# Down projections of a feed-forward as seven block products in place of eight

## The diff under test

With the down tile laid out as four quarters (2 feature halves x 2 output halves), the 2 x 2 x 2 block products of a step become seven (the Winograd form of Strassen's scheme), each summed over all 16 steps in its own PSUM bank. Its operands are three of the tile's quarters and three of the token blocks as they are, and sums of quarters and of token blocks. GpSimd forms the four sums of quarters (eight additions of 256 columns) and the low part of one of them (two more); VectorE forms four sums of 128 x 128 token blocks and the low parts of the rest; ScalarE rounds the new high parts and now also copies the two up banks to SBUF, where VectorE sums them in one operation. Only bank 0 is left for most up blocks. After the last step the seven banks are combined into the four totals. The buffers lie where earlier stages had theirs. Cut to its core:

```diff
+        PRODUCTB = {1: 5, 2: 6, 4: 7, 3: 4, 5: 1, 6: 2, 7: 3}
@@ tensor
+            def quarter_products(j, *names):
+                m = downs[j]
+                wh, wl = (w.rearrange("p (k c) -> p k c", k=4) for w in parts(m))
+                sh, sl = (w.rearrange("p (k c) -> p k c", k=3) for w in sums_parts(j))
...
+                pair = {1: (ah[:, 0, 0, :], al[:, 0, 0, :], wh[:, 0, :], wl[:, 0, :]),
+                        2: (ah[:, 0, 1, :], al[:, 0, 1, :], wh[:, 1, :], wl[:, 1, :]),
+                        4: (ah[:, 1, 1, :], al[:, 1, 1, :], wh[:, 2, :], wl[:, 2, :]),
+                        3: (th_[:, 3, :], tl_[:, 3, :], wh[:, 3, :], wl[:, 3, :]),
+                        5: (th_[:, 1, :], tl_[:, 1, :], sh[:, 0, :], sl[:, 0, :]),
+                        6: (th_[:, 2, :], tl_[:, 2, :], sh[:, 1, :], sl[:, 1, :]),
+                        7: (th_[:, 0, :], tl_[:, 0, :], sh[:, 2, :], sl[:, 2, :])}
+                for n in names:
...
+                    e.matmul(o, high, w_high, start=j == 0, stop=False)
+                    e.matmul(o, high, w_low, start=False, stop=False)
+                    mm = e.matmul(o, low, w_high, start=False, stop=j == 15)
...
-                for j in range(16):
-                    b = 2 * (j % 2)
-                    if j:
-                        wide(tile_at[2, "up", j, 0], (b, b + 1), lp)
...
-                    free[b], free[b + 1] = ff_sum[2, j, 0], ff_sum[2, j, 1]
-                    if j:
-                        down(tile_at[2, "down", j - 1, 0], j - 1, False)
...
+                for j in range(1, 16):
+                    wide_block(ups[j], 0, up_bank(j, 0), lp)
+                    free[up_bank(j, 0)] = ff_low[2, j, 0]
+                    if j > 1:
+                        quarter_products(j - 2, 3, 5, 6, 7)
+                    wide_block(ups[j], 1, up_bank(j, 1), lp)
+                    free[up_bank(j, 1)] = ff_low[2, j, 1]
+                    quarter_products(j - 1, 1, 2, 4)
+                quarter_products(14, 3, 5, 6, 7)
+                quarter_products(15, 1, 2, 6, 7, 4, 5, 3)
@@ scalar
+                for j in range(16):
                     if j:
-                        ahead(2, "down", j - 1, 0)
+                        features_high(j - 1)
+                    evict(j, 0)
+                    if j > 1:
+                        quarters_high(j - 1)
+                    if j:
+                        sums_high(j - 1)
...
+                    evict(j, 1)
+                    if j < 14:
+                        split(ups[j + 2])
@@ vector
+                def sums_low(j):
+                    q.wait_ge(*sums_hi[j])
+                    high, low = sums_parts(j)
+                    e.tensor_tensor(low[:, 0:1024], sums_at[j % 2][:, 0:1024], high[:, 0:1024].bitcast(F32),
+                                    ALU.subtract).then_inc(*sums_lo(j))
...
+                    e.tensor_tensor(z, both[:, :, 0, :], both[:, :, 1, :], ALU.add).then_inc(*ff_sum(2, j))
...
+                    e.scalar_tensor_tensor(z, z, 0.0, z, ALU.max, ALU.mult).then_inc(*ff_glu(2, j))
...
+                    e.tensor_tensor(ts[:, 0:2, :], g[:, 0:2, :], g[:, 1:4:2, :], ALU.subtract).then_inc(*dve())
                     q.wait_ge(*q.prev)
+                    e.tensor_tensor(ts[:, 2, :], ts[:, 0, :], g[:, 3, :], ALU.add).then_inc(*dve())
+                    q.wait_ge(*q.prev)
+                    e.tensor_tensor(ts[:, 3, :], ts[:, 2, :], g[:, 2, :], ALU.subtract).then_inc(*tokens_sum(j))
                     q.wait_ge(*gh_done[m])
                     e.tensor_tensor(gl[:, j % 2, :, :], z, gh[:, j % 2, :, :].bitcast(F32), ALU.subtract).then_inc(*gl_done(m))
+                    q.wait_ge(*tokens_hi[j])
+                    e.tensor_tensor(tokens_low[j % 2], token_sums, tokens_high[j % 2].bitcast(F32),
+                                    ALU.subtract).then_inc(*tokens_lo(j))
...
+                    if 0 < j < 15:
+                        split(ups[j + 1])
+                    if j > 1:
+                        split(downs[j - 1])
                     if j:
-                        ahead(2, "down", j - 1, 0)
...
+                        sums_low(j - 1)
...
+                    hidden_and_sums(j)
@@ gpsimd
+            def weight_sums(j):
+                r, o = raw[:, downs[j] % RAW, :], sums_at[j % 2]
+                q.wait_ge(*landed(downs[j]))
+                if j >= 2:
+                    q.wait_ge(*sums_lo[j - 2])
+                    q.wait_ge(*sums_lo_g[j - 2])
...
+                pieces(o[:, 0:512], r[:, 1024:1536], r[:, 0:512], ALU.subtract).then_inc(*pool())
+                pieces(o[:, 1024:1536], r[:, 1536:2048], r[:, 1024:1536], ALU.add)
...
+                pieces(o[:, 512:1024], r[:, 1536:2048], o[:, 0:512], ALU.add).then_inc(*pool())
...
+                pieces(r[:, 1024:1536], o[:, 512:1024], r[:, 512:1024], ALU.subtract).then_inc(*summed_w(j))
...
+            for j in range(16):
+                if j < 15:
+                    weight_sums(j + 1)
+                sums_low(j)
```

More of the change, by code:

```diff
@@ L286, in program, with again, sums_parts @@
         ones = PT[:, 1, 0:128]
+        def again(name, at, cols, dt):
+            return nc.alloc_sbuf_tensor_at(name, [128, cols], dt, offset=at)[:, :]
+        fast_at = pq_at + 224
+        odd_high = again("odd_high", fast_at, 2048, F32R)
+        sums_at = [again(f"sums{i}", fast_at + 8192 + 6144 * i, 1536, F32) for i in range(2)]
+        shared_high = again("shared_high", fast_at + 20480, 1536, F32R)
+        shared_low = again("shared_low", fast_at + 26624, 1536, F32R)
+        odd_low = again("odd_low", fast_at + 32768, 2048, F32R)
+        token_sums = again("token_sums", fast_at + 40960, 512, F32)
+        tokens_high = [again("tokens_high", xn_at, 512, F32R), mg[:, 0, :, :].rearrange("p f q -> p (f q)")]
+        tokens_low = [again("tokens_low", xn_at + 2048, 512, F32R), mg[:, 1, :, :].rearrange("p f q -> p (f q)")]
+        def sums_parts(j):
+            if j == 15:
+                free_slot = split_slot(ups[14])
+                return whi[:, free_slot, 0:1536], wlo[:, free_slot, 0:1536]
+            return shared_high, shared_low
+        PRODUCTB = {1: 5, 2: 6, 4: 7, 3: 4, 5: 1, 6: 2, 7: 3}
+        total_at = {(0, 0): sums_at[0][:, 0:512], (1, 0): sums_at[1][:, 0:512], (1, 1): sums_at[1][:, 512:1024],
+                    (0, 1): sums_at[1][:, 1024:1536]}
         def merged_at(b):
@@ L388, in stacked @@
             return whi[:, split_slot(m), 0:1024].rearrange("p (k i c) -> p k i c", k=8, i=2)
+        ups = [tile_at[2, "up", j, 0] for j in range(16)]
+        downs = [tile_at[2, "down", j, 0] for j in range(16)]
+        last_out = tile_at[2, "out", 1, 1]
+        ODD_SLOT = 3
         def split_slot(m):
+            if m in ups:
+                return nth[ups[ups.index(m) % 2]] % SPL
+            if m in downs:
+                return ODD_SLOT if downs.index(m) % 2 else nth[last_out] % SPL
             return nth[m] % SPL
         def slot_before(m):
+            if m in ups[2:]:
+                return ups[ups.index(m) - 2]
+            if m in downs:
+                return downs[downs.index(m) - 2] if downs.index(m) > 1 else last_out
             return order[nth[m] - SPL] if nth[m] >= SPL else None
@@ L403, in parts @@
         def parts(m):
+            if split_slot(m) == ODD_SLOT:
+                return odd_high, odd_low
             return whi[:, split_slot(m), :], wlo[:, split_slot(m), :]
@@ L755, in wide, with wide_block @@
                     mm.then_inc(*(used(m) if j else half_used(m)))
+            def wide_block(m, i, bank, ready):
+                wh, wl = (w.rearrange("p (k c) -> p k c", k=8) for w in parts(m))
+                s, b = slice(128 * i, 128 * i + 128), PB[bank]
+                q.wait_ge(*hi[m])
+                bank_free(bank)
+                for k in range(7):
+                    q.wait_ge(*ready[k])
+                    e.matmul(b[:, :], wh[:, k, s], hb2[:, k, :, :].rearrange("p i q -> p (i q)"), start=k == 0, stop=False)
+                q.wait_ge(*ready[7])
+                q.wait_ge(*lo_of(m)[m])
+                for k in range(8):
+                    e.matmul(b[:, 0:L], wl[:, k, s], hh[:, k, :], start=False, stop=False)
+                mm = e.matmul(b[:, :], wh[:, 7, s], hb2[:, 7, :, :].rearrange("p i q -> p (i q)"), start=False, stop=True)
+                mm.then_inc(*(used(m) if i else half_used(m)))
@@ new lines, in quarter_products @@
+            def quarter_products(j, *names):
+                m = downs[j]
+                wh, wl = (w.rearrange("p (k c) -> p k c", k=4) for w in parts(m))
+                sh, sl = (w.rearrange("p (k c) -> p k c", k=3) for w in sums_parts(j))
+                ah, al = (g[:, j % 2, :, :].rearrange("p f (t q) -> p t f q", t=2) for g in (gh, gl))
+                th_, tl_ = (g[j % 2].rearrange("p (i q) -> p i q", i=4) for g in (tokens_high, tokens_low))
+                pair = {1: (ah[:, 0, 0, :], al[:, 0, 0, :], wh[:, 0, :], wl[:, 0, :]),
```

(183 more changed lines are left out.)

40 lines of the change are left out of this document (23 added, 17 removed).

## The computation

```python
        u = rms_norm(h, norm_mlp_pre[l])                                        # h: 256 tokens x 1024
        hid = jnp.square(jax.nn.relu(jnp.einsum("btd,df->btf", u, w_up[l])))    # 1024 -> 4096
        m = jnp.einsum("btf,fd->btd", hid, w_down[l])                           # 4096 -> 1024
        h = h + rms_norm(m, norm_mlp_post[l])
```

## The kernel as it stood

| | |
|---|---|
| time, median of 3 (lowest, highest) | 1020.5 us (1020.02, 1020.83) |
| span of the profiled execution | 1018.8 us |
| busy over the span: TensorE, VectorE, ScalarE, GpSimd | 99%, 74%, 55%, 23% |
| busy in 940 to 960 us, a stretch of this feed-forward | 20.00, 13.40, 7.16, 0.00 of 20 us |
| granted TensorE clock in that stretch | 1.00 |

### One profiled run, no edit

One profiled execution on the slowest core, in us unless ns is written; L12 is line 12 of the kernel. 1 busy time (PEld: TensorE's weight loads), 2 busy tenths in 40 slices (PEclk: granted clock), 3 DMA queues, 4 the chain that ended last, 5 costly groups with the idle time before them and its releaser, 6 DMA issues.

```text
span 1018.8 us, 14751 instructions
## 1 busy us (share of the span) xinstructions
PE 1010.3 (99%) x5688; PEld 851.1 (84%) x5688; DVE 758.5 (74%) x1208; ACT 556.8 (55%) x848; POOL 232.6 (23%) x322
## 2 busy tenths in 40 slices
PE   9999999999999999999999999999999999999997
PEld 6877788888888877788888888998888888888886
DVE  6997568788777887578787778888865457766665
ACT  6575566545556466656554556845544455334433
POOL 0572600000000272800000004019947620000000
PEclk9999999999999999999999999999999999999999
DMA  9641545555554351365554544553445556564541
GB/s 362 232 159 59 176 155 207 190 182 207 194 180 173 114 218 42 125 221 193 212 195 177 207 168 163 171 201 119 170 150 184 204 186 227 191 214 174 182 149 41
DMA packets 27894, 180.24 MB, mean 177 GB/s; under 512 B 3120, under 2 KB 3248, under 8 KB 7472
## 3 DMA queue, kind: packets, MB, share of 16 engines
q1 hardware_dynamic: 27824, 179.30, 49.5%
HBM read 178.24 MB, written 1.05 MB: 176 GB/s over the span
## 4 chain that ended last, share of the span: by engine, by line
PE 97%; DVE 1%; ACT 1%; DMA 0%; issue 0%; SPq 0%; DVEq 0%
PE pb L747 17%; PE pb L752 10%; PE pb L609 9%; PE pb L610 9%; PE pb L612 8%; PE pb L772 6%; PE pb L771 6%; PE pb L773 6%; PE pb L754 3%; PE pb L1017 2%; PE pb L970 2%; PE pb L673 1%; PE pb L672 1%; PE pb L674 1%; PE pb L709 1%; PE pb L985 1%
## 5 line engine op out<-in xcount | busy, mean ns | idle before, releaser
L1895 DVE TENSOR_TENSOR wlo<-raw,whi 128x2048 fp32r<-128x2048 f32 (+1 forms) x125 | 282.8, 2265 | 102.4 <-ACT whi L1374 102.2
L1374 ACT ACTIVATE whi<-raw 128x2048 fp32r<-128x2048 f32 x159 | 298.5, 1881 | 60.5 <-PE pb L612 34.6
L2772 POOL TENSOR_TENSOR wlo<-raw,whi 128x256 fp32r<-128x256 f32 x268 | 206.8, 810 | 318.9 <-ACT whi L1374 315.2
L747 PE MATMUL pb<-hb,whi 128*128 128x512 f32 x770 | 183.7, 389 | 0.0
L747 PEld LDWEIGHTS pb<-hb,whi 128*128 128x128 f32 x770 | 144.6, 188 | 30.4
L609 PE MATMUL pb<-whi,hb 128*128 128x512 f32 x336 | 134.2, 399 | 0.1
L610 PE MATMUL pb<-wlo,hb 128*128 128x512 f32 x336 | 130.9, 390 | 0.0
L612 PE MATMUL pb<-whi,hb 128*128 128x512 f32 x320 | 124.9, 390 | 0.0
L752 PEld LDWEIGHTS pb<-hb,wlo 128*128 128x128 f32 x880 | 112.8, 191 | 4.3
L752 PE MATMUL pb<-hb,wlo 128*128 128x256 f32 x880 | 114.2, 283 | 0.0
L772 PE MATMUL pb<-wlo,gh 128*128 128x512 f32 x280 | 109.2, 390 | 0.0
(11 more groups left out here) (404 smaller groups left out, 1558.8 us busy)
## 6 DMA issues: line engine op xcount, KB each, us to landing
raw<-wst SPq DMA_DIRECT2D x159, 1024.0 KB, 4.8
raw<-wst SPq DMA_DIRECT2D x10, 512.0 KB, 4.3
gb<-gains SPq DMA_DIRECT2D x3, 512.0 KB, 6.4
XN<-xt SPq DMA_DIRECT2D x2, 512.0 KB, 5.3
X<-x SPq DMA_DIRECT2D x1, 1024.0 KB, 12.1
out<-X SPq DMA_DIRECT2D x4, 256.0 KB, 2.0
PQ<-prm SPq DMA_DIRECT2D x1, 909.0 KB, 4.5
raw<-wst SPq DMA_DIRECT2D x2, 256.0 KB, 7.3
```

The source lines that it names most:

```text
L747: e.matmul(b[:, :], wh[:, k, s], hb2[:, k, :, :].rearrange("p i q -> p (i q)"), start=k == 0, stop=False)
L1374: e.activation(whi[:, split_slot(m), 0:w], raw[:, m % RAW, 0:w], ACT.Copy).then_inc(*hi(m))
L1895: e.tensor_tensor(wlo[:, split_slot(m), s], raw[:, m % RAW, s], whi[:, split_slot(m), s].bitcast(F32), ALU.subtract).then_inc(*lo_v(m))
L2772: g = e.tensor_tensor(wlo[:, split_slot(m), s], raw[:, m % RAW, s], whi[:, split_slot(m), s].bitcast(F32), ALU.subtract)
```

## Timing with the edit

Slower: a run takes 5.6% more time than it did.

The changed kernel takes 1077.3 us (median of 4 runs, 1077.2 to 1077.7) against 1020.5 us (1020.0 to 1020.8). The ratio is 1.0559, 95% interval 1.0544 to 1.0574. It is slower by 57 us. The span of its profiled execution is 1076.4 us, 57.6 us more than before.

The account below looks back on a forecast made before the run. The prediction took VectorE, held up by GpSimd on SBUF, to bound the feed-forward in place of TensorE: sixteen steps at 14.3 us in place of 11.0 add 53 us, the final sums about 1, giving 1074 us, between 1048 and 1098.

Parts of the forecast that it names:

- TensorE's saving, 0.68 us a step: Feed-forward down tile: three of 24 products of 0.227 us go, 10.9 us over 16 steps, leaving TensorE 10.3 us a step.
- VectorE's work, 9.4 us a step, under TensorE's 10.3: Feed-forward step: VectorE's subtractions, four 512-column operations and three short ones take some 9.4 us, alone still fitting under 10.3.
- That the two engines add up, 14.3 us a step: Feed-forward step on SBUF: VectorE's 9.4 us plus 10 x 0.53 for GpSimd's pieces, less about 0.4 of overlapping overhead.
- That VectorE then bounds the stretch: Feed-forward: at an estimated 14.3 us a step, VectorE sets the time in place of TensorE.
- Sixteen steps at the full difference, +53 us: Whole feed-forward: sixteen steps at 14.3 us in place of 11.0 add 53 us.
- The chain of sums after the last product, about +1 us: End of the feed-forward: the longer chain of sums behind TensorE's last product adds about 1 us.
- The other side, 1011 us if the engines hindered each other little: Feed-forward steps: VectorE's 9.4 us stay under TensorE's 10.3, kernel ends near 1011 us; faster by over 0.2% given 0.12.

## Afterwards

### Why the prediction came true, and where its sum was off

**The main cause.** The kernel got slower because GpSimd's sums of weight quarters hold up VectorE's operations on SBUF, and the two engines' work adds up: 14.1 us a step where TensorE had needed 11.0. With GpSimd's operations cut to one instruction of 16 columns each from the third step on, and the order and waits left in place, the kernel took 1024.3 us in place of 1077.3, and a step 10.35 us in place of 14.12. The saving of three products a step was real (TensorE's own step fell to 10.3 us), but it shows in a step only when the other two engines stay under it.

**TensorE's saving, 0.68 us a step: right.** With GpSimd's columns gone, TensorE was busy 20.00 of 20 us at a step of 10.35 us.

**VectorE's work, 9.4 us a step, under TensorE's 10.3: right.** With GpSimd's columns gone, TensorE and no longer VectorE set the step. With all sums moved to VectorE a step was 12.51 us, of which the moved work is about 3.0 (four operations at 0.6 and half a microsecond of wider subtraction), leaving 9.5.

**That the two engines add up, 14.3 us a step: right, measured 14.12.** VectorE's ten instructions of a step got longer by 0.35 to 0.54 us each (the short ones least), together about 4.6 us on 9.5; the forecast had 4.9 on 9.4. The loss followed the columns of GpSimd's pieces: a VectorE subtraction of 1024 columns took 1211 ns while GpSimd was idle, 1237 beside pieces of 16 columns, 1752 beside 256 and 2305 beside 512. Halving VectorE's tile subtractions, with GpSimd's work unchanged, cut the step to 12.16 us and the kernel to 1049.2, so it was not GpSimd's own speed either. Forming all the sums on VectorE, with no work left out, gave 1053.9 us: for this work GpSimd's help costs more than doing without it.

**That VectorE then bounds the stretch: half right.** VectorE had no idle time, but neither had GpSimd, apart from 0.17 us a step, and the profile's chain of waits ran through GpSimd alone. It is the pair that bounds the stretch. Relieving either one shortened the step.

The Trainium skill, in SBUF — State Buffer, section "SBUF: two separate sides", says that a VectorE operation with two SBUF inputs and a GpSimd operation that reads SBUF use one shared port pair as an exclusive lock, for the whole instruction. The trace agrees that they alternate: ten VectorE instructions and ten GpSimd pieces fill 14.12 us, with 0.17 us of idle time on GpSimd and none on VectorE. It does not agree on the whole instruction, if that is taken as the piece's record: VectorE's 9.5 us and ten records of at least 0.72 us would be 16.7 us a step. What VectorE loses is 0.54 us for a piece of 256 columns.

The Trainium skill, in GPSIMD Engine Reference, section "Elementwise — side-by-side cycle accounting", gives about 2.6 cycles for each element of a two-input operation; at the 1.2 GHz it uses, that is an estimate of 0.55 us for 256 columns. The trace agrees: GpSimd's shortest records are 0.72 us for 256 columns and 1.26 us for 512, so 256 columns more take 0.54 us, and 0.54 us is also what VectorE lost to such a piece.

**Sixteen steps at the full difference, +53 us: the total was met partly by luck.** The stretch came to 53.2 us, but not as sixteen steps of 3.3 us. The twelve steps in the middle cost 36.4 us (13.9 against 10.9 us on average), where twelve times 3.3 is 39.6: a full step was 14.12 us, and in the first of the twelve, 11.97 us long, half of VectorE's instructions were not held up. The first steps, up to the third sum of features, cost 6.6 us more, which is two times 3.3. The rest, from the fifteenth sum to the last product, cost 10.2 us where two steps would be 6.6. An error of 3.2 us and one of 3.6 us cancel.

**What the last step costs was not foreseen.** VectorE takes the last down tile's weights ahead of the last features, and the sums of that tile's quarters come late from GpSimd. ScalarE waits for them, then VectorE for ScalarE, and TensorE for VectorE:

```profile
1050.51 1.91 ACT L1975 ACTIVATE odd_high<-raw 128x2048 fp32r<-128x2048 f32 x1 [5.51 <-POOL raw L2985]
```

```profile
1052.45 2.29 DVE L2035 TENSOR_TENSOR odd_low<-raw,odd_high 128x2048 fp32r<-128x2048 f32 x1 [4.77 <-ACT odd_high L1975]
```

```profile
1060.18 0.77 PE L854 MATMUL pb<-odd_high,gh 128*128 128x512 f32 x1 [7.33 <-DVE gl L2887]
1060.75 0.63 PE L855 MATMUL pb<-odd_low,gh 128*128 128x512 f32 x1
1061.17 0.63 PE L856 MATMUL pb<-odd_high,gl 128*128 128x512 f32 x1
```

The last 21 products then run from 1060.18 to 1067.67 us. That is 7.5 us, where 21 times 0.227 is 4.8: after the gap of 7.3 us the first twelve start 0.43 us apart, the lower of the clock's two levels, and the granted clock of the last 16 us is 0.71. No run changed the order of the last step, so its share is read from the waits alone.

**The chain of sums after the last product, about +1 us: too small.** It costs 3.3 us (8.7 us against 5.4 from the last product to the end). Another 1.2 us, which the forecast had at nothing, is lost ahead of the feed-forward. There GpSimd's first sums run beside VectorE's updates of X, which take 2.29 us in place of 1.42, and TensorE waits for these. Together with the 53.2 us this makes, but for rounding, the 57.6 us by which the profiled executions differ.

**The other side, 1011 us if the engines hindered each other little: too low even for its own case.** With GpSimd's columns cut to 16 the kernel still took 1024.3 us, 4 us over the kernel before. The trace of that run shows why. Its steps are right, but TensorE stands 2.6 us in the first steps and 3.6 us before the last products, those products partly run at the lower clock, and the tail of 8.7 us stays. What is saved in the steps is lost at the two ends. So 53 of the 57 us hang on GpSimd's columns, and even without them this kernel is no faster than the one before.

**Left open.** Whether a better order of the last step and of the final sums would bring the seven products under the kernel before, with the sums of weights formed elsewhere (for instance ahead of time), was not tried.

### What to carry to other kernels

Before giving GpSimd work to relieve VectorE, add the two up: what both do on SBUF in a step is one budget, here 9.5 us of VectorE and 4.6 us for GpSimd's ten pieces (not the 7.3 us that their records alone would give), and the idle share of GpSimd (23% busy over the span before) says nothing about it. Fewer TensorE products bring time only while every other engine's step, with its waits for the others, stays below TensorE's new one. An engine that fills the chain of waits is not thereby the slow one: change the other engine's work alone and see whether the first gets faster.

### What the runs showed of the hardware

- A piece of GpSimd's work shows its waiting as busy time: the same 256-column addition has records from 723 to 2789 ns after the change, the longest beside VectorE's tile subtractions, which take 2.29 us alone. With these halved the longest piece of a step fell from 2.78 to 1.72 us. VectorE's records hold the wait too.
- What a piece costs VectorE is less than the piece's record: 0.54 us for a 256-column addition whose shortest record is 0.72 us, and 1.09 us for one of 512 whose shortest record is 1.26 us. A 16-column addition, whose shortest record is 0.22 us, costs 0.03 us.
- VectorE's reductions that read PSUM (674 to 693 ns each) kept their length, with a median of 681 to 682 ns, when additions were put on GpSimd beside the kernel before. With the up banks copied to SBUF first, the sum that replaces two of them is a single operation of 0.69 us alone but 1.22 us beside GpSimd.
- In the kernel before with ten GpSimd additions a step alongside, VectorE's work on SBUF (about 6.0 us alone) filled only about half of a step of 11.0 us, and GpSimd still needed 12.0 us for ten pieces worth 7.3.
